# Which experts are rewritten beforehand, where the rewriting runs, and how the first weights of a projection are loaded

## The chip, the cores and the metric

The kernel runs on all 8 cores of one Trainium2 chip. Each core computes one of the 8 sequences of the batch on its own, with its own copy of all weights; the cores exchange nothing. The metric is the device time of the slowest core in microseconds. A core has five engines that follow one queue of instructions each: TensorE (PE, matrix products), VectorE (DVE), ScalarE (ACT), GpSimd (POOL) and SyncE (SP). Transfers are issued by SyncE, ScalarE or GpSimd and carried out by 16 DMA engines of the core, which all queues share. Only GpSimd's transfers can change the type of the data on the way.

## The reference

One layer of a bidirectional encoder on x (8 sequences, 4096 tokens, 1024 channels, float32):

```
h  = rmsnorm(x)
[qA kA vA | qB kB vB | gA gB] = h @ W_in                 (1024 x 5888)
yA = dilated window attention, 3 groups of 4 heads, merged by softmax denominators
yB = 2-D neighbourhood attention, 8 heads
x  = x + W_o( sigmoid(gA) * (yA @ P_A) + sigmoid(gB) * (yB @ P_B) )
h2 = rmsnorm(x)
for each of 16 experts: take the 512 tokens with the highest router probability,
    x[tokens] += gate * ( (silu(h2 @ W_gate) * (h2 @ W_up)) @ W_down )   (each matrix 1024 x 1024)
```

All weights are float32 in memory; the products run in bf16.

## The kernel before

The kernel runs in six stages that share one layout of the on-chip memory.

**Projection** (0 to 737 us). The 32 tiles of x (128 tokens each) are loaded by SyncE into six buffers `xt`, normalised (ScalarE, GpSimd) and transposed by TensorE into `hT`. Beside it, from the fifth step on, TensorE multiplies each new tile with the first three chunks of W_in (256 columns each); an item of this kind is listed by `va_items`. Then the other 20 chunks follow with `hT` complete: `itemsB` lists the items, each eight matrix instructions into one of four PSUM banks `psA`. Kind 'd' and 'n' items are queries and keys, 'v' values, 'g' gates (sigmoid by ScalarE, L608). Results go through seven staging buffers `stg`, each filled by two items and stored by SyncE to `qkT` or `sgT`. Chunks of W_in are loaded in pairs by GpSimd with a cast (`load_wpair`), a pair ahead of its use, one transfer for a pair where its columns adjoin.

**Attention** (to 1070 us): the dilated part, then the neighbourhood part.

**Merge** (1070 to 1395 us). For a block of 512 tokens, 16 halves of outputs (`half_at`) are made by TensorE (P_A, P_B: L1449, L1451), multiplied by the gates on VectorE (`m1`, `m2`: L1381, L1382), added by GpSimd into `mT` (L1327), and then each of its four tiles of 128 tokens goes through W_o (L1434), the residual sum (L1371), the second norm and the router. SyncE loads a tile of x and stores a tile of the output and of h2 for each (L1316, L1311, L1307). The gates of a block are one load of 2048 rows of 1 KB (`load_gates`, `sb_sg<-sgT`), two buffers; from the third block on ScalarE issues them (L1066), once the block before the previous one is done.

**Routing** (to 1476 us), and **experts** (to the end), 45 us each: gathers by GpSimd, W_gate and W_up (L1829, L1835), W_down (L1849), and scatter-adds by GpSimd. The weights of expert x are loaded when expert x - 2 is done with its buffers.

**Rewriting.** Weights of the experts in the list `PRE` are rewritten beforehand as bf16 into `wcv`, in 24 pieces each: a piece is 128 rows of 1024 numbers, read as float32 (512 KB) and written as bf16 (256 KB), one DMA of GpSimd's queue (`convert`). `convert_next(e, n)` issues the next n pieces of a fixed sequence, so where the calls stand sets how many pieces run in which stage: 12 after the norm, then in `B_pool` one each time the sum `due` of the items' paces reaches a threshold, 23 in the dilated part, 42 in the neighbourhood part, and the rest in `E_pool`. SyncE then loads a rewritten expert (6 MB) as it is; an expert outside `PRE` is loaded by GpSimd with a cast (12 MB read). SyncE waits for all pieces before its first load of an expert.

GpSimd's queue thus holds the pieces, the loads of W_in, the gathers and the scatters, in the order of the program.

Of the kernel before, what the change touches and what calls it, by code (L numbers as in the profile page):

```python
# [112 lines left out]
GV_COL = {'qa': 0, 'ka': 1, 'qn': 2, 'kn': 3}  # L113
CW = 256

PRE = [1, 2, 3, 4, 6, 7, 9, 10, 12, 14]

K = 1024

# [10 lines left out]
def build_program():  # L130
# [9 lines left out]
    win_d = din("w_in", [D, 5888])  # L140
# [47 lines left out]
    with ExitStack() as es:  # L188
# [89 lines left out]
        a_ht = sem("a_ht")  # L278
        cs_ld = sem("cs_ld")
        w_ld = sems("w_ld", 2)  # L280
        b_mm = sem("b_mm")
        b_vact = sem("b_vact")
        b_vdve = sem("b_vdve")
# [151 lines left out]
        def load_wpair(e, pr):  # L435

            if pr >= 2:
                e.wait_ge(b_mm, max(chunk_end[2 * pr - 4], chunk_end[2 * pr - 3]))
            own = [ci for ci in (2 * pr, 2 * pr + 1) if ci < len(chunks)]
            if w_one[pr]:  # L440
                col0 = chunks[own[0]][1]
                e.dma_start(out=wbf[pr % 2][:], in_=win_d[:, col0:col0 + 2 * CW].rearrange("(c p) n -> p c n", p=128)).then_inc(w_ld[pr % 2], 16)
            else:
                for ci in own:
                    col0 = chunks[ci][1]
                    e.dma_start(out=wchunk(ci), in_=win_d[:, col0:col0 + CW].rearrange("(c p) n -> p c n", p=128)).then_inc(w_ld[pr % 2], 16)
# [31 lines left out]
        def B_mm_pe(e, i):  # L478

            n, ci, kd, j, tb = itemsB[i]  # L480
            if n == first_of[ci]:
                e.wait_ge(w_ld[ci // 2 % 2], w_landed[ci])
            if n >= 4:
                psA_free(e, n - 4)
            ps = psA[n % 4]
            wb_ = wchunk(ci)
            if kd == 'v':
                tok = v_tokens(n)
                for c in range(8):
                    ins = e.matmul(ps[:, 0:CW], lhsT=tok(hT[:, c, :]), rhs=wb_[:, c, :],  # L490
                                   start=(c == 0), stop=(c == 7))
            else:
                for c in range(8):
                    ins = e.matmul(ps[:], lhsT=wb_[:, c, j * 128:(j + 1) * 128],  # L494
                                   rhs=hT[:, c, tb * 512:(tb + 1) * 512], start=(c == 0), stop=(c == 7))
            ins.then_inc(b_mm, 1)
# [10 lines left out]
        def AB_sp(e):  # L507
            e.dma_start(out=g1[:], in_=g1_d).then_inc(g1_ld, 16)
            e.dma_start(out=gv[:], in_=gv_d).then_inc(g1_ld, 16)
            for t in range(6):  # L510
                if t == 5:
                    e.wait_ge(w_ld[0], w_landed[0])
                load_x(e, t)
            for s in range(NT + 4):
                if s + 6 < NT:
                    load_x(e, s + 6)
                if s == 26:
                    e.dma_start(out=cosT[:], in_=cos_d).then_inc(cs_ld, 16)
                    e.dma_start(out=sinT[:], in_=sin_d).then_inc(cs_ld, 16)
            e.dma_start(out=cst[:], in_=cst_d).then_inc(const_ld, 16)  # L520
            e.dma_start(out=wr[:], in_=wr_d.rearrange("(c p) e -> p c e", p=128)).then_inc(wr_ld, 16)
# [167 lines left out]
        def B_pool(e):  # L689
            load_wpair(e, 2)  # L690
            e.wait_ge(cs_ld, 32)
            due = 0.0
            for i in range(NB1, NB + 3):
                if i < NB:
                    n, ci, kd, j, tb = itemsB[i]
                    if n == first_of[ci] and ci % 2 == 0 and ci // 2 + 1 < (len(chunks) + 1) // 2:
                        load_wpair(e, ci // 2 + 1)
                if NB1 <= i - 2 < NB:
                    n, ci, kd, j, tb = itemsB[i - 2]
                    if kd == 'd':  # L700
                        d = nd[n]
                        e.wait_ge(b_nrm, nq[n])
                        if d > 2:
                            e.wait_ge(b_add, d - 2)
                        e.tensor_tensor(out=t1[d % 2][:], in0=qnb[d % 3][:], in1=cosT[:, tb * 512:(tb + 1) * 512],  # L705
                                        op=ALU.mult).then_inc(b_t1, 1)
                    due += PACE[kd]
                    if due >= 5.3:
                        due -= 5.3
                        e.wait_ge(b_mm, n + 1)  # L710
                        convert_next(e, 1)

# [605 lines left out]
        def E_pool(e):  # L1318
            for u in range(NU):
                q = half_at(u, 2)  # L1320
                if q is not None:
                    tb, j = q // 16, q % 16
                    ob, hf = j // 2, j % 2
                    e.wait_ge(e_m, 2 * (q + 1))
                    if tb >= 2 and j == 0:
                        e.wait_ge(e_px, 8 * (tb - 1))
                    e.tensor_tensor(out=mT[tb % 2][:, ob, hf * 256:(hf + 1) * 256], in0=m1[q % 2][:], in1=m2[q % 2][:],  # L1327
                                    op=ALU.add).then_inc(e_mT, 1)
                    if q % 3 == 0:
                        convert_next(e, 1)  # L1330

        def E_dve(e):
            e.wait_ge(g2_ld, 16)
# [682 lines left out]
```

## Time and profile before

| | us |
|---|---|
| median of 3 runs | 2211.07 (2205.15 to 2245.54) |
| profiled execution, time | 2207.66 |
| profiled execution, span of the slowest core (core 0) | 2206.0 |
| spans of the cores | 2176.1 to 2206.0 |
| TensorE busy on core 0 | 1976.9 (90%) |
| VectorE, ScalarE, GpSimd busy | 986.6, 1001.9, 616.4 |

All times of a trace count from the start of the span of its core, core 0 where none is named. A busy time is the sum of an engine's instructions. "Idle before" is the time in which an engine stood still ahead of an instruction, with what released it. The "DMA share" is the mean share of time in which the 16 DMA engines had a record under way; where records of several queues overlap it can exceed 1. "To landing" is the time from the issue of a transfer until its data is complete. The chain is followed back from the last instruction, at each step to what released it. Queue q0 is GpSimd's, q1 SyncE's, q10 ScalarE's.

### The profile page before, as it was taken

The page shows a single profiled execution, that of the slowest core. Times are in us where ns is not written, and L with a number is a line of the kernel's source. Part 1 is how long each engine was busy: PE and PEld are TensorE (multiplying, and loading weights), DVE is VectorE, ACT ScalarE, POOL GpSimd, SP SyncE. Part 2 cuts the span into 40 slices and gives each one's busy share as a digit, 9 for nine tenths or more (in the row PEclk, how much of TensorE's full clock was granted, in tenths as well). Part 3 has the DMA queues.
Part 4 walks back from the last instruction along what each step waited for, and adds up shares of the span by engine and source line. Part 5 has one row for each costly group of instructions (what it writes and reads, how often), then busy time and mean ns, then how long its engine had stood idle before and what let it go on. Part 6 is the DMA issues. An engine that isn't in the chain of part 4 may idle for free.

```text
span 2206.0 us, 42302 instructions; the slowest of 8 cores (2176.1 to 2206.0 us)
## 1 busy us (share of the span) xinstructions
PE 1976.9 (90%) x14169; PEld 1085.9 (49%) x14169; DVE 986.6 (45%) x1679; ACT 1001.9 (45%) x1742; POOL 616.4 (28%) x706
## 2 busy tenths in 40 slices
PE   6999999999999978777768879559999999999997
PEld 5964444476444545443445546434444444444443
DVE  4558995530000466777745556563232223222210
ACT  5567778843333566876334334312232222322222
POOL 4446662111110101121434433203222131323221
PEclk9999999999999797888989889769999999999999
DMA  9969889997998886899899897656779989899994
GB/s 227 241 106 134 130 127 141 140 148 144 173 158 143 169 206 155 116 174 144 133 218 222 206 227 190 193 103 186 199 189 194 277 140 233 203 210 197 229 175 71
DMA packets 168225, 384.48 MB, mean 174 GB/s; under 512 B 14928, under 2 KB 58064, under 8 KB 157520
## 3 DMA queue, kind: packets, MB, share of 16 engines
q0 software_dynamic: 85856, 170.66, 53.0%
q1 hardware_dynamic: 69776, 198.53, 32.3%
q10 hardware_dynamic: 12384, 12.58, 2.2%
q8 instruction: 121, 1.98, 0.4%
q14 instruction: 88, 0.72, 0.1%
HBM read 401.36 MB, written 163.58 MB: 256 GB/s over the span
## 4 chain that ended last, share of the span: by engine, by line
PE 72%; DVE 8%; DMA 7%; issue 6%; ACT 4%; POOL 2%; DVEq 0%; ACTq 0%; POOLq 0%; SPq 0%
PE ps_psA L494 18%; PE ps_psG L1829 10%; PE ps_psG L1835 10%; PE ps_psG L1849 10%; DMA sb_sg<-sgT 6%; PE ps_psA L490 6%; PE ps_psX L1434 3%; PE ps_yd L903 2%; PE ps_sps L872 2%; POOL sb_t L705 1%; PE ps_psE L1451 1%; DVE sb_stg L679 1%; PE ps_tpG L1797 1%; PE ps_yb L1112 1%; PE ps_msps L587 1%
## 5 line engine op out<-in xcount | busy, mean ns | idle before, releaser
L494 PE MATMUL ps_psA<-sb_hT,sb_wbf 128*128 128x512 bf16 x2304 | 523.3, 379 | 0.0
L494 PEld LDWEIGHTS ps_psA<-sb_hT,sb_wbf 128*128 128x128 bf16 x2304 | 225.0, 98 | 260.6
L1922 DVE TENSOR_TENSOR sb_actT<-sb_sa,ps_psG 128x512 bf16<-128x512 f32 x128 | 88.0, 688 | 467.5 <-PE ps_psG L1835 464.7
L1829 PE MATMUL ps_psG<-sb_xinT,sb_wgu 128*128 128x512 bf16 x1024 | 243.5, 381 | 1.1 <-DVE sb_xinT L1898 1.1
L1835 PE MATMUL ps_psG<-sb_xinT,sb_wgu 128*128 128x512 bf16 x1024 | 242.3, 379 | 0.0
L1849 PE MATMUL ps_psG<-sb_wdn,sb_actT 128*128 128x512 bf16 x1024 | 223.8, 379 | 1.2 <-DVE sb_actT L1922 1.2
L1875 ACT ACTIVATE sb_sa<-ps_psG 128x512 f32<-128x512 f32 x128 | 76.4, 597 | 317.2 <-PE ps_psG L1829 317.2
L1763 POOL DMA_INDIRECT out<-sb_yst,sb_idx_all x64 | 101.4, 1585 | 286.1 <-ACT sb_yst L1887 229.6
L1327 POOL TENSOR_TENSOR sb_mT<-sb_m,sb_m 128x256 bf16<-128x256 f32 x128 | 116.7, 917 | 158.4 <-DVE sb_m L1382 157.9
L1835 PEld LDWEIGHTS ps_psG<-sb_xinT,sb_wgu 128*128 128x128 bf16 x1024 | 100.5, 98 | 121.3 <-issue 1.1
L1829 PEld LDWEIGHTS ps_psG<-sb_xinT,sb_wgu 128*128 128x128 bf16 x1024 | 99.4, 98 | 119.5 <-issue 3.0
L1849 PEld LDWEIGHTS ps_psG<-sb_wdn,sb_actT 128*128 128x128 bf16 x1024 | 99.5, 98 | 118.4 <-issue 1.7
L1887 ACT ACTIVATE sb_yst<-ps_psG,sb_gate_all 128x512 f32<-128x512 f32 x128 | 88.0, 687 | 138.3 <-PE ps_psG L1849 138.3
L962 DVE TENSOR_TENSOR sb_pt<-sb_pt,sb_cstb 128x768 bf16<-128x768 bf16 (+2 forms) x64 | 38.6, 606 | 248.8 <-ACT sb_pt L938 248.5
L490 PE MATMUL ps_psA<-sb_wbf,sb_hT 128*128 128x256 bf16 x1280 | 147.8, 275 | 1.2 <-DVE sb_stg L661 1.1
L608 ACT ACTIVATE sb_stg<-ps_psA 128x512 bf16<-128x512 f32 x128 | 76.3, 597 | 142.3 <-PE ps_psA L494 136.9
L1753 POOL DMA_INDIRECT sb_xg<-h,sb_idx_all x64 | 66.4, 1037 | 260.9 <-DVE sb_idx_all L1702 246.3
L490 PEld LDWEIGHTS ps_psA<-sb_wbf,sb_hT 128*128 128x128 bf16 x1280 | 131.2, 111 | 12.1 <-issue 2.0
L705 POOL TENSOR_TENSOR sb_t<-sb_qnb,sb_cosT 128x512 f32<-128x512 bf16 x96 | 111.9, 1166 | 78.2 <-DVE sb_stg L679 72.6
L1163 ACT ACTIVATE sb_ptn<-ps_spn 128x930 bf16<-128x930 f32 (+8 forms) x128 | 101.7, 818 | 36.7 <-PE ps_spn L1132 36.5
L1434 PE MATMUL ps_psX<-sb_WO,sb_mT 128*128 128x512 bf16 x512 | 117.9, 384 | 0.0
L614 ACT ACTIVATE sb_sqb<-ps_psA 128x512 bf16<-128x512 f32 x160 | 95.5, 597 | 37.6 <-PE ps_psA L494 31.5
(164 smaller groups left out, 3054.0 us busy)
## 6 DMA issues: line engine op xcount, KB each, us to landing
sb_wgu<-wcv SPq DMA_DIRECT2D x40, 1024.0 KB, 13.9
sb_xt<-x SPq DMA_DIRECT2D x64, 512.0 KB, 8.7
wcv<-w_gate POOLq DMA_DIRECT2D x80, 256.0 KB, 10.9
wcv<-w_up POOLq DMA_DIRECT2D x80, 256.0 KB, 11.5
qkT<-sb_stg SPq DMA_DIRECT2D x80, 256.0 KB, 8.8
wcv<-w_down POOLq DMA_DIRECT2D x80, 256.0 KB, 8.4
sb_wdn<-wcv SPq DMA_DIRECT2D x20, 1024.0 KB, 15.8
sgT<-sb_stg SPq DMA_DIRECT2D x64, 256.0 KB, 10.4
```

The costliest lines, as they stand in the source:

```text
L490: ins = e.matmul(ps[:, 0:CW], lhsT=tok(hT[:, c, :]), rhs=wb_[:, c, :], start=(c == 0), stop=(c == 7))
L494: ins = e.matmul(ps[:], lhsT=wb_[:, c, j * 128:(j + 1) * 128], rhs=hT[:, c, tb * 512:(tb + 1) * 512], start=(c == 0), stop=(c == 7))
L614: e.activation(out=sqb[q % 3][:], in_=ps[:], func=AF.Square).then_inc(b_sq, 1)
L705: e.tensor_tensor(out=t1[d % 2][:], in0=qnb[d % 3][:], in1=cosT[:, tb * 512:(tb + 1) * 512], op=ALU.mult).then_inc(b_t1, 1)
L1163: e.activation(out=ptn[G % 6][:, :, 0:w], in_=spn[G % 2][:, :, 0:w], func=AF.Exp, scale=0.125).then_inc(d_exp, 1)
L1327: e.tensor_tensor(out=mT[tb % 2][:, ob, hf * 256:(hf + 1) * 256], in0=m1[q % 2][:], in1=m2[q % 2][:], op=ALU.add).then_inc(e_mT, 1)
L1434: ins = e.matmul(psX[ch][:], lhsT=mT[tb % 2][:, c, a * 128:(a + 1) * 128], rhs=WO[:, c, ch * 512:(ch + 1) * 512], start=(c == 0), stop=(c ...
L1763: e.indirect_dma_start(out=out_d, out_offset=bass.IndirectOffsetOnAxis(ap=idx_all[:, x, sc:sc + 1], axis=0), in_=yst[sc][:], in_offset=Non ...
L1829: ins = e.matmul(pa[:], lhsT=wgu[2 * k_][:, c, fsl], rhs=xT[:, c, :], start=(c == 0), stop=(c == 7))
L1835: ins = e.matmul(pu[:], lhsT=wgu[2 * k_ + 1][:, c, fsl], rhs=xT[:, c, :], start=(c == 0), stop=(c == 7))
L1849: ins = e.matmul(psG[i % 5][:], lhsT=aT[:, fc, sc * 128:(sc + 1) * 128], rhs=wdn[k_][:, fc, ch * 512:(ch + 1) * 512], start=(fc == 0), sto ...
L1887: e.activation(out=yst[sc][:, ch * 512:(ch + 1) * 512], in_=psG[i % 5][:], func=AF.Copy, scale=gate_all[:, x, sc:sc + 1]).then_inc(g_y, 1)
```

## The change

It has four parts. The list `PRE` has nine experts for ten: 3, 6 and 9 leave it, 5 and 8 enter, so experts 0, 3, 6, 9, 11, 13 and 15 are cast when they are loaded. The pieces are now 216 for 240. The threshold of `B_pool` is 4.6 for 5.3, which makes 139 pieces beside the projection for 121. `E_pool` issues no pieces (43 before). And the first pair of chunks of W_in is two transfers with a semaphore each; SyncE holds tiles 4 and 5 of x for the first of them, where it held tile 5 for the pair.

```diff
-PRE = [1, 2, 3, 4, 6, 7, 9, 10, 12, 14]
+PRE = [1, 2, 4, 5, 7, 8, 10, 12, 14]
...
+        w0_ld = sem("w0_ld")
...
         def load_wpair(e, pr):
...
-            if w_one[pr]:
+            if pr == 0:
+                for ci, landed in ((0, w0_ld), (1, w_ld[0])):
+                    col0 = chunks[ci][1]
+                    e.dma_start(out=wchunk(ci), in_=win_d[:, col0:col0 + CW].rearrange("(c p) n -> p c n", p=128)).then_inc(landed, 16)
+            elif w_one[pr]:
...
         def B_mm_pe(e, i):
-            if n == first_of[ci]:
+            if n == first_of[ci] and ci == 0:
+                e.wait_ge(w0_ld, 16)
+            elif n == first_of[ci]:
                 e.wait_ge(w_ld[ci // 2 % 2], w_landed[ci])
...
         def AB_sp(e):
             for t in range(6):
-                if t == 5:
-                    e.wait_ge(w_ld[0], w_landed[0])
+                if t == 4:
+                    e.wait_ge(w0_ld, 16)
                 load_x(e, t)
...
         def B_pool(e):
                     due += PACE[kd]
-                    if due >= 5.3:
-                        due -= 5.3
+                    if due >= 4.6:
+                        due -= 4.6
                         e.wait_ge(b_mm, n + 1)
                         convert_next(e, 1)
...
         def E_pool(e):
-                    if q % 3 == 0:
-                        convert_next(e, 1)
```

GpSimd's queue in the merge, first block of tokens, before (`sb_mT` is the merged block, L230 a piece):

```order
L1327 TENSOR_TENSOR sb_mT_148<-sb_m_177,sb_m_179 128x256
L230 DMA wcv<-w_up 128x1024
L1327 TENSOR_TENSOR sb_mT_148<-sb_m_178,sb_m_180 128x256
L1327 TENSOR_TENSOR sb_mT_148<-sb_m_177,sb_m_179 128x256
L1327 TENSOR_TENSOR sb_mT_148<-sb_m_178,sb_m_180 128x256
L230 DMA wcv<-w_up 128x1024
```

The same place in the change:

```order
L1334 TENSOR_TENSOR sb_mT_148<-sb_m_177,sb_m_179 128x256
L1334 TENSOR_TENSOR sb_mT_148<-sb_m_178,sb_m_180 128x256
L1334 TENSOR_TENSOR sb_mT_148<-sb_m_177,sb_m_179 128x256
L1334 TENSOR_TENSOR sb_mT_148<-sb_m_178,sb_m_180 128x256
L1334 TENSOR_TENSOR sb_mT_148<-sb_m_177,sb_m_179 128x256
```

Every third sum had a piece behind it; now the sums stand alone.

GpSimd's queue in the projection, at its first items of queries, before (`sb_t` is the product with the cosine, one an item):

```order
L705 TENSOR_TENSOR sb_t_91<-sb_qnb_88,sb_cosT 128x512
L705 TENSOR_TENSOR sb_t_90<-sb_qnb_89,sb_cosT 128x512
L705 TENSOR_TENSOR sb_t_91<-sb_qnb_87,sb_cosT 128x512
L230 DMA wcv<-w_up 128x1024
L705 TENSOR_TENSOR sb_t_90<-sb_qnb_88,sb_cosT 128x512
L705 TENSOR_TENSOR sb_t_91<-sb_qnb_89,sb_cosT 128x512
L230 DMA wcv<-w_up 128x1024
```

The same place in the change:

```order
L712 TENSOR_TENSOR sb_t_91<-sb_qnb_88,sb_cosT 128x512
L712 TENSOR_TENSOR sb_t_90<-sb_qnb_89,sb_cosT 128x512
L230 DMA wcv<-w_up 128x1024
L712 TENSOR_TENSOR sb_t_91<-sb_qnb_87,sb_cosT 128x512
L712 TENSOR_TENSOR sb_t_90<-sb_qnb_88,sb_cosT 128x512
L230 DMA wcv<-w_up 128x1024
```

The pieces stand two items apart throughout, where it was now two and now three.

SyncE's queue at the start, tiles of x (`w_ld0` counts the pair of chunks of W_in), before:

```order
L451 DMA sb_xt_55<-x 128x1024
L451 DMA sb_xt_56<-x 128x1024
L451 DMA sb_xt_57<-x 128x1024 [waits w_ld0]
L451 DMA sb_xt_52<-x 128x1024 [waits a_xn]
```

And in the change:

```order
L456 DMA sb_xt_55<-x 128x1024
L456 DMA sb_xt_56<-x 128x1024 [waits w0_ld]
L456 DMA sb_xt_57<-x 128x1024
L456 DMA sb_xt_52<-x 128x1024 [waits a_xn]
```

The wait stands one tile earlier, and is for the first chunk alone.

## Rows read from the trace of the kernel before

**Rows 1.** Spans of the cores (us, TensorE's granted clock), and core 5's wait at L1381 (us, times).

```profile
core 5: 2195.3 us, clock 0.942
...
  DMA sb_sg<-sgT: 36.7, 3
```

**Rows 2.** Stretches of core 0: length, busy times (instructions), PEclk, DMA share, GB/s.

```profile
1080.00:1400.00 320.00, 258.39 (x2082) 167.62 (x2080) 173.70 (x359) 122.59 (x262) 133.11 (x165) 0.92 0.85 204
1145.00:1165.00 20.00, 20.00 (x180) 13.85 (x178) 12.75 (x27) 9.85 (x23) 10.70 (x14) 1.00 0.81 199
```

**Rows 3.** The chain in the merge: start us, us, what.

```profile
1091.86 46.60 DMA sb_sg<-sgT
1142.44 3.46 PE ps_psX L1434 x16
1150.25 3.46 PE ps_psX L1434 x16
...
1172.22 48.92 DMA sb_sg<-sgT
1225.17 4.72 PE ps_psX L1434 x16
...
1255.93 44.20 DMA sb_sg<-sgT
```

**Rows 4.** Waits of 1085 to 1400 us, and VectorE at the first of them.

```profile
DVE sb_m L1381 <- DMA sb_sg<-sgT: 51.7, 3, 19.3
...
1138.63 0.42 DVE L1381 TENSOR_TENSOR sb_m<-ps_psE,sb_sg 128x256 f32<-128x256 f32 x1 [18.04 <-DMA sb_sg<-sgT]
```

**Rows 5.** DMA queues, 1172 to 1202 us (records, MB, share), and landing of L1066's loads.

```profile
q1 hardware_dynamic: 1242, 3.75, 45.8%
q0 software_dynamic: 621, 1.15, 29.3%
q10 hardware_dynamic: 1642, 1.68, 22.9%
...
DMA to landing us min/median/max: 24.5/43.8/53.4
```

**Rows 6.** Projection, 560 to 600 us; landing at L741; the gates' stores of 680 to 720 us.

```profile
560.00:600.00 40.00, 40.00 (x187) 18.09 (x185) 0.00 (x0) 13.72 (x23) 4.13 (x8) 1.00 1.20 159
ACT sb_stg L608 <- DMA sgT<-sb_stg: 5.3, 3, 2.3
DMA to landing us min/median/max: 2.3/8.9/22.8
q0 software_dynamic: 1814, 2.93, 60.8%
q1 hardware_dynamic: 1818, 3.41, 59.1%
sgT<-sb_stg SPq DMA_DIRECT2D x11, 256.0 KB, 4.5
```

**Rows 7.** The start: one row of the chain, ScalarE at tile 5, TensorE's third step.

```profile
2.33 19.57 DMA sb_wbf<-w_in
...
26.48 1.06 ACT L458 ACTIVATE sb_junk<-sb_xt 128x1024 bf16<-128x1024 f32 x1 [5.77 <-DMA sb_xt<-x]
...
33.95 1.91 PE L490 MATMUL ps_psA<-sb_wbf,sb_hT 128*128 128x256 bf16 x16
```

**Rows 8.** Landing of W_in: L442 (pairs), L446 at 36.6 and at 232.8 us (halves).

```profile
DMA to landing us min/median/max: 9.5/21.5/27.7
DMA to landing us min/median/max: 16.4/24.1/31.8
DMA to landing us min/median/max: 9.2/11.7/14.1
```

**Rows 9.** Expert 5: GpSimd's first load, landing of its six loads, its first product.

```profile
1643.03 0.82 POOL L1737 DMA_DIRECT2D sb_wgu<-w_gate  x1 [7.86 <-PE ps_psG L1835]
...
DMA to landing us min/median/max: 12.2/26.4/56.3
...
1703.86 1.89 PE L1829 MATMUL ps_psG<-sb_xinT,sb_wgu 128*128 128x512 bf16 x8
```

## The prediction

> **What bounds the kernel now.** I read the profile from the outside in. First the spans by core and the profiled time: 2207.66 us for the slowest core's span of 2206.0, against a median of 2211.07, so the sum below is made against 2207.66 and its result is a difference that I carry over. The slowest core is what counts, and core 5 is at 2195.3 us with a shorter wait of the kind that matters here [rows 1]. Then the stretches of core 0: in the merge TensorE is busy 258 of 320 us while the DMA engines are at 0.85; in the middle of a block of tokens it is busy 20.00 of 20 us at a granted clock of 1.00 [rows 2]. So the merge has two speeds: TensorE-bound, and stopped. The chain of waits says what stops it: three loads of gates, issued at 1091.86, 1172.22 and 1255.93 us, take 46.6, 48.9 and 44.2 us [rows 3]. The waits give the price: VectorE waits 51.7 us for them in three pieces, the first of 18.04 us [rows 4]. TensorE waits behind VectorE, since the products go through two PSUM banks.
>
> **Why the gate loads are late.** Their need is 1138.63 - 18.04 = 1120.6, 28.7 us after the issue. A load is 2048 rows of 1 KB, 128 for each of 16 engines. In the stretch of the second load one record took 0.229 x 30 x 16 / 1642 = 67 ns on the gates' queue, 177 ns on SyncE's, 227 ns on GpSimd's [rows 5]. One block of tokens lasts 4 x 7.8 = 31.2 us when nothing stops it (the products of W_o are 7.81 us apart, as 1150.25 - 1142.44 in the chain). It needs 19.2 us of SyncE's records (5.24 MB of x, out and h2, at 3.75 MB in 1242 records: 1736 records), 8.6 us of gates, and 9.7 us of conversions (5.33 pieces of 128 rows, 8 for each engine): 37.5 us of work in 31.2. That is more than the engines have; the stalls are the overrun, about once in two blocks.
>
> **Term 1, no pieces in the merge (43 fewer).** Left are 27.8 us of work in 31.2. Beside a steady queue of SyncE (19.2 / 4 = 4.8 us of each 7.8) the gates get 3.0 us of each 7.8, 45 of their 128 records: landing after 7.8 x 128 / 45 = 22.2 us, before the 28.7 at which it is needed. Bounds: alone 8.6 us; with one SyncE record ahead of every gate record 128 x (67 + 177) = 31.2 us. I take 22. The whole wait goes; what is late next is nothing but TensorE itself. With it go the slow restarts, 4.72 us for 16 products where 3.46 is usual [rows 3]; the first restart shows none, so I count it twice, 2.5 us. On core 0 this is -54.2. Core 5 waits 36.7 us for the same loads [rows 1], so -39.2, to 2156.1: it becomes the slowest core (core 0 goes to 2151.8). GpSimd's 43 issues of 0.53 us beside it were off the path, cost nothing and give nothing.
>
> **Term 2, eighteen more pieces beside the projection (139 for 121, one each 4.6 units of pace for 5.3).** They are issued by GpSimd, which waits for TensorE before each, so no engine loses. Their place is the DMA engines. TensorE is busy 40.00 of 40 us at the busiest place, 560 to 600, where the engines' share is 1.20 [rows 6]. Behind it, ScalarE already waits 5.3 us in three pieces for a staging buffer, since stores of gates take up to 22.8 us [rows 6] and seven buffers, each filled by two items of 1.71 us (187 matmuls, eight an item, in 40 us), hold 24. TensorE does not see it: ScalarE is idle 1.1 us of each item and four PSUM banks lie between. With 15% more pieces these waits may triple, to 16 us, most of it taken by that idle time. Bounds: 0, and the price of 18 pieces if the engines were full, 18 x 8 x (214 + 208 ns) = 61 us (both record times from 560 to 600 [rows 6]). I take +1.5, near the lower end, because the row nearest to it is a TensorE without a gap, and because after the last load of w_in the stores are back at 4.5 us [rows 6]: the queue empties. If this cover went, each microsecond of ScalarE's wait beyond some 5 would be TensorE's.
>
> **Term 3, the start.** Now the pair of chunks lands 19.57 us after 2.33, and the sixth x tile, held for it, comes so late that ScalarE is idle 5.77 us [rows 7]. After the change chunk 0 (half the bytes, but again 1024 rows, now of 1 KB) should land near 17; tiles 4 and 5 are issued then and land near 21 and 23, so tile 4 is 2 us later and tile 5 3 us earlier than now. But chunk 1 follows in the same queue, and the two chunks are 2048 rows where the pair was 1024. Chunk 1 is first needed by the third step of products, now at 33.95 us [rows 7]. The nearest rows are the pair that is already loaded as two transfers: beside x tiles 16.4 and 31.8 us, in a quiet stretch 9.2 and 14.1, where a pair as one transfer took 9.5 at best [rows 8]. By 31.8, chunk 1 lands at 34.1 and nothing is gained. Bounds -3.5 and +2 (tile 4 late and chunk 1 late). I take -1.0.
> The Trainium skill ("DMA: Bandwidth & Descriptors", Specifications) puts the smallest transfer that runs at line rate at 512 bytes; the halves write rows of exactly that, so by the page the split costs nothing, chunk 1 would land as the pair does, and the sum would be 2.5 us lower. The quiet stretch disagrees, 14.1 against 9.5 us, and the measurement is used.
>
> **Term 4, nine rewritten experts.** Experts 0, 3, 6, 9, 11, 13 and 15 are now cast on the way in; no two in a row, and 9 to 15 alternate as 11 to 15 do now. For one such expert the loads are issued from 1643.03 on; its first product is at 1703.86, and w_down is needed after 16 groups of eight products, 16 x 1.73 = 28 us, later. The six loads take at most 56.3 us, the last of them issued near 1662.4, so w_down is there at 1719, 12 us before 1731 [rows 9]. Cost 0. Expert 3's loads take the place of a 6 MB read on SyncE's queue; gathers queue behind them as they do now for the others.
>
> **Sum.** Core 5: 2195.3 - 39.2 + 1.5 - 1.0 + 0 = 2156.6; the profiled time lies 1.7 above the span: 2158.3, rounded 2158, 49 below the profiled 2207.66. Against the median of 2211 that is 2.4% less; about 2% is what a measurement of this kernel can tell from no change, and 2% less is 2167.
>
> **The rivals.**
> (a) The gate loads stay a little late: 31.2 us instead of 22, 2.5 us for each of six loads, 15 us, so 2173. For it: even in the stalls, with hardly a piece about, the quickest load took 24.5 us [rows 5]. Against it: then two loads ran at once. Chance 0.18.
> (b) The extra pieces cost a middle price in the projection: store landings grow past 29 us in the 110 us around 560 to 650 and TensorE follows at the stores' pace, some 15% slower there: 16 us, 2173. For it: the waits of 5.3 us. Against it: no gap in TensorE now. Chance 0.10.
> (c) Slower than before: the projection becomes DMA-bound. Mechanism: records of GpSimd's and SyncE's queues alternate, 422 ns for two; stores then land later than seven buffers cover, ScalarE keeps PSUM, TensorE waits. It decides once GpSimd's queue never empties between two loads of w_in. Price 61 us: 2158 - 1.5 + 61 = 2218, slower than 2211 by 0.3%. Against it: by the same count the kernel now has 10.9 x 3.4 + 64 x 0.422 = 64 us of such work in each 55 us of two chunks of gates, and yet TensorE has no gap and the queue empties. Chance 0.05.
> (d) The pieces come earlier but the slowest core is set by pauses elsewhere (the spans of the cores differ by 30 us, the gate waits by less): 10 us more, 2168. Chance 0.07; the forecast keeps 0.60.
>
> **Range and chances.** 2158 is the likeliest case's. It spans 2146 (all of term 3, core 0's gain on every core) to 2167. (a) and (b) lie at 2173 with some 8 us around, and the range takes them in: 2146 to 2182, leaving (c) and tails. Faster by over 2% (below 2167): the forecast's 0.60 and half of (d), less its own tail, 0.61. Slower by over 2% (above 2255): only more than (c), 0.02. Between: 0.37.
>
> **What would show it.** In the profile after: no wait of VectorE for gates, ACT-queue loads landing in 20 to 28 us, products of W_o 7.8 us apart throughout. In the projection: ScalarE's waits for sgT stores below 20 us, TensorE 40 of 40. At the start: the sixth x tile's ScalarE step near 23 us, the third step of products at 32 to 34. In the experts: spacing 45 us throughout. Wrong if gate waits remain over 10 us, if TensorE shows gaps between 540 and 700 us, or if a wait for w_in's second chunk stands at the start.

## The result, and the profile after

The changed kernel takes 2150.12 us (median of 4 runs, 2146.25 to 2151.43), against 2208.23 us for the kernel before beside it. The ratio is 0.9738 (95% interval 0.9714 to 0.9763), 2.6% faster. The profiled execution takes 2151.43 us, where 2158 was forecast. In some executions of every version the cores of one die show a lower granted clock and a longer time; ratios are taken without them, medians are of all executions.

The spans of the changed kernel's cores (us, TensorE's granted clock), and from its page the shares of the chain:

```profile
core 0: 2133.5 us, clock 0.959
core 1: 2141.0 us, clock 0.957
...
core 4: 2149.8 us, clock 0.955
...
core 6: 2147.8 us, clock 0.956
```
```profile
PE 79%; DVE 7%; issue 5%; ACT 4%; DMA 2%; POOL 1%; DVEq 0%; another core or an unknown queue 0%; ACTq 0%; POOLq 0%; SPq 0%
```

The slowest core is now core 4, 56.2 us below the old core 0. The chain consists of transfers for 2% of the span; it was 7%.

**The merge.** Core 4's stretch from 1085 to 1320 us (columns as in [rows 2]), what VectorE and TensorE waited for there, and the DMA queues and landings of the same stretch:

```profile
1085.00:1320.00 235.00, 227.44 (x1866) 151.38 (x1893) 159.71 (x334) 109.89 (x234) 107.72 (x117) 1.00 0.70 214
```
```profile
DVE sb_m L1386 <- PE ps_psE L1456: 37.3, 31, 1.5
DVE sb_x L1376 <- PE ps_psX L1439: 29.1, 33, 1.1
...
PE ps_psE L1454 <- DVE sb_m L1387: 1.9, 4, 0.5
```
```profile
q1 hardware_dynamic: 12240, 37.23, 49.7%
q10 hardware_dynamic: 12384, 12.58, 19.2%
...
sb_xt<-x SPq DMA_DIRECT2D x28, 512.0 KB, 5.9
sb_sg<-sgT ACTq DMA_DIRECT2D x6, 2048.0 KB, 14.3
```

The same loads of gates on core 0 of the kernel before, 1085 to 1400 us:

```profile
sb_sg<-sgT ACTq DMA_DIRECT2D x6, 2048.0 KB, 35.1
```

TensorE is busy 227.4 of 235 us. VectorE's 51.7 us of waits for gates [rows 4] have no row any more; it waits for TensorE, and 4.4 us for ScalarE. A gate load lands after 14.3 us (median of six), where the median of the same six was 35.1 and the three that VectorE waited for took 44 to 49 [rows 3]; the 43.8 of [rows 5] is of eight loads, two of them issued during the attention. The DMA engines' share is 0.70.

**Stage by stage.** The first and last starts of each stage's matrix products give the length of each stage. Mean over the 8 cores, with the lowest and highest in brackets; the second line of the changed kernel is a later execution (z0 below):

| us | 1st product of L501 | projection | to the merge | merge | routing | experts |
|---|---|---|---|---|---|---|
| before | 125.8 | 610.8 (610.7 to 611.0) | 325.6 (312.8 to 334.8) | 312.6 (297.7 to 327.5) | 85.4 | 719.6 (718.9 to 720.1) |
| changed | 125.8 | 613.5 (611.6 to 620.5) | 322.4 (317.6 to 329.3) | 265.7 (265.1 to 266.5) | 83.4 | 720.6 (719.0 to 724.2) |
| changed, again | 124.3 | 611.6 (611.3 to 611.6) | 321.6 (315.9 to 323.9) | 265.6 (264.9 to 266.1) | 83.5 | 719.5 (718.6 to 720.4) |

The merge gives 46.9 us in the mean, and the spread of 30 us between cores in it is gone. All the rest is a few microseconds.

**Where the changed kernel still waits.** In the projection, the waits for a store's landing on core 4, core 0 and core 6 (us, times, longest):

```profile
ACT sb_stg L615 <- DMA sgT<-sb_stg: 15.7, 6, 5.7
PE ps_psA L501 <- ACT sb_stg L615: 2.6, 1, 2.6
```
```profile
ACT sb_stg L615 <- DMA sgT<-sb_stg: 28.1, 10, 4.1
```
```profile
ACT sb_vst L476 <- DMA vn<-sb_vst: 18.9, 5, 6.4
DVE sb_vst L481 <- DMA vn<-sb_vst: 14.3, 4, 6.0
PE ps_psA L497 <- ACT sb_vst L476: 4.8, 2, 3.4
```

ScalarE's waits for `sgT` stores were 5.3 us [rows 6]. On core 0 they are 28.1 us, and its projection is 1.9 us longer than before (612.9 for 611.0); on core 4 they are 15.7 us, and TensorE waits 2.6 us behind them. Core 6 lost 9.6 us (620.5 for 610.9), most of it at another place, the v items between 500 and 530 us, whose staging buffers `vst` were not stored in time. In the experts only core 4 shows a real stop, for a gather:

```profile
2035.94 0.61 PE L1802 MATMUL ps_tpG<-sb_cstb,sb_xg 128*128 128x128 bf16 x8 [4.20 <-DMA sb_xg<-h,sb_idx_all]
```

**The start.** The chain of core 4, the landing of the two halves, ScalarE's fifth and sixth tile, and TensorE:

```profile
2.32 14.21 DMA sb_wbf<-w_in
...
16.61 4.97 DMA sb_xt<-x
```
```profile
DMA to landing us min/median/max: 14.2/15.4/16.6
```
```profile
21.72 1.06 ACT L463 ACTIVATE sb_junk<-sb_xt 128x1024 bf16<-128x1024 f32 x1 [5.03 <-DMA sb_xt<-x]
...
23.39 1.06 ACT L463 ACTIVATE sb_junk<-sb_xt 128x1024 bf16<-128x1024 f32 x1
```
```profile
25.05 1.01 PE L575 MATMUL ps_tp<-sb_cstb,sb_xn 128*128 128x128 bf16 x8 [5.76 <-POOL sb_xn L559]
25.86 3.62 PE L497 MATMUL ps_psA<-sb_wbf,sb_hT 128*128 128x256 bf16 x16
...
31.97 1.91 PE L497 MATMUL ps_psA<-sb_wbf,sb_hT 128*128 128x256 bf16 x16
```

Chunk 0 lands at 16.5 us and chunk 1 at 19.9 (issued at 3.3, 16.6 later). The stop has moved from the sixth tile to the fifth: ScalarE waits 5.03 us for tile 4 where it waited 5.77 for tile 5 on core 0 [rows 7]; the first products start at 25.86 and the third step at 31.97 us, where core 4 of the kernel before had 23.01 and 33.50. Over the 8 cores the third step starts at 33.1 us in the mean, for 33.8. The mean start of L501 is the same 125.8 us.

### The profile page after: what moved, and what is told of

Same layout as the page of the kernel before. It is cut to its first block, busy times and chain, and to the rows that moved or that the text cites. A ratio compares the mean times of both kernels' runs of the same rounds, so it can differ in the third digit from the quotient of the medians.

```text
span 2149.8 us, 42135 instructions; the slowest of 8 cores (2133.5 to 2149.8 us)
## 1 busy us (share of the span) xinstructions
PE 1958.3 (91%) x14007; PEld 1082.3 (50%) x14169; DVE 985.1 (46%) x1679; ACT 1003.1 (47%) x1742; POOL 611.5 (28%) x689
## 4 chain that ended last, share of the span: by engine, by line
PE 79%; DVE 7%; issue 5%; ACT 4%; DMA 2%; POOL 1%; DVEq 0%; another core or an unknown queue 0%; ACTq 0%; POOLq 0%; SPq 0%
PE ps_psA L501 19%; PE ps_psG L1834 10%; PE ps_psG L1840 10%; PE ps_psG L1854 10%; PE ps_psA L497 6%; PE ps_psX L1439 5%; PE ps_psE L1456 2%; PE ps_yd L910 2%; PE ps_sps L879 2%; DMA sgT<-sb_stg 1%; PE ps_psE L1454 1%; PE ps_msps L594 1%; PE ps_tpF L1427 1%; PE ps_tpG L1802 1%; DVE sb_wsum L988 1%
## 5 line engine op out<-in xcount | busy, mean ns | idle before, releaser
L501 PE MATMUL ps_psA<-sb_hT,sb_wbf 128*128 128x512 bf16 x2253 | 520.1, 379 | 5.3 <-ACT sb_stg L615 2.6
L501 PEld LDWEIGHTS ps_psA<-sb_hT,sb_wbf 128*128 128x128 bf16 x2304 | 224.8, 98 | 263.4 <-issue 3.1
L1834 PE MATMUL ps_psG<-sb_xinT,sb_wgu 128*128 128x512 bf16 x991 | 239.1, 380 | 3.3 <-DVE sb_xinT L1903 1.4
L1840 PE MATMUL ps_psG<-sb_xinT,sb_wgu 128*128 128x512 bf16 x1010 | 239.0, 379 | 0.7
L633 ACT ACTIVATE sb_rstd<-sb_lnb 128x512 f32<-128x512 f32 x160 | 101.0, 632 | 23.9 <-ACT sb_lnb L629 0.4
## 6 DMA issues: line engine op xcount, KB each, us to landing
sb_wdn<-wcv SPq DMA_DIRECT2D x18, 1024.0 KB, 19.2
```

The lines of the kernel that those rows point to most:

```text
L633: e.activation(out=rstd[q % 2][:], in_=lnb[q % 2][:], func=AF.Exp, scale=-0.5).then_inc(b_rstd, 1)
L1834: ins = e.matmul(pa[:], lhsT=wgu[2 * k_][:, c, fsl], rhs=xT[:, c, :], start=(c == 0), stop=(c == 7))
L1840: ins = e.matmul(pu[:], lhsT=wgu[2 * k_ + 1][:, c, fsl], rhs=xT[:, c, :], start=(c == 0), stop=(c == 7))
```

## The experiments

The theory under test: the gates were late because SyncE's tiles, the gates and GpSimd's pieces together asked more of the 16 DMA engines than they could do in a block of tokens, and every other part of the change is worth nothing. Rivals: one expert fewer to rewrite, the start, GpSimd's time to issue, the form of the gates' records. Then: how near are the places to which the pieces went to the same fate? (The kernel before issues 42 pieces in the merge: its list of 240 ends one ahead of the 43rd call. x2 adds 43.) Ratios are to the kernel before, run on the same chip. There it took 2199.84 us (x), 2215.51 (y) and 2200.11 (z), so times of different letters are not compared, only ratios and stages.

### x1: the start undone

```diff
-            if pr == 0:
-                for ci, landed in ((0, w0_ld), (1, w_ld[0])):
...
-            elif w_one[pr]:
+            if w_one[pr]:
...
-                if t == 4:
-                    e.wait_ge(w0_ld, 16)
+                if t == 5:
+                    e.wait_ge(w_ld[0], w_landed[0])
```

> The changed kernel with the start of the kernel before: chunks 0 and 1 of w_in as one transfer, SyncE's hold at the sixth x tile. Theory (the gain is the merge's alone; the split of the first load moves work at the start but gives nothing): 2148 to 2152 us, 2150 for the changed kernel, and its first product of the steady projection (L501) starts within 1 us of the changed kernel's mean over the cores, 125.8 us. Rival (the split carries 1.0 us or more, as the prediction had it): 2151 or above, up to 2153.5. Rival (the start is a large part of the gain): above 2160.

2144.39 us, ratio 0.976 (0.9733 to 0.9787), against 0.9738 and, later, 0.9748 for the changed kernel. (The time itself is below the expected 2148 to 2152; here the kernel before is faster too.) First product of L501: 125.4 us in the mean, within 0.4 of the changed kernel, while two executions of that differ by 1.5 us (125.8, 124.3). This run alone can't tell 1 us from nothing. All profiled executions together say a little more: the start of L501 is 124.8 us in the mean of the ten with the split (123.6 to 125.9), and 125.5 in the mean of the four without it (125.2 to 125.9), so the split seems to be worth 0.7 us. That the start is a large part of the gain is ruled out.

### x2: the pieces back in the merge

```diff
+                    if q % 3 == 0:
+                        k = q // 3
+                        n, m, c = k // 24, k % 24 // 8, k % 8
+                        e.dma_start(out=wx_d[n, m, :, c, :], in_=(wg_d, wu_d, wd_d)[m][(0, 3)[n], c * 128:(c + 1) * 128, :]).then_inc(cv_st, 16)
```

> The changed kernel plus 43 pieces of the same size and form in the merge at the places where the kernel before had them; they copy weights of experts 0 and 3 to a scratch tensor that nobody reads. Nine experts, the projection's 139 pieces and the start stay as changed. Theory (the gates were late because the DMA engines had 37.5 us of work in each 31.2 us): the stalls come back whole: gate loads of 44 to 50 us, VectorE waiting 35 to 55 us for them on each core, 2190 to 2205 us. Rival (the gain came from rewriting one expert fewer, or from the start): no more than 5 us above the changed kernel, 2150 to 2155 us. Rival (GpSimd's issue slots): as slow as the theory says; the next kernel tells the two apart.

2190.45 us, ratio 0.9964 (0.9951 to 0.9977): nearly the whole gain is gone with that edit alone. VectorE waits 25.9 to 46.7 us for gates, by core, where 35 to 55 was expected on each. The merge is 294.9 to 316.1 us by core, 305.1 in the mean, and the routing stage is back at 84.9 from 83.4. The wait on the slowest core (7), and the queues of its merge:

```profile
DVE sb_m L1392 <- DMA sb_sg<-sgT: 46.7, 3, 21.4
```
```profile
q1 hardware_dynamic: 12240, 37.23, 43.0%
q0 software_dynamic: 5551, 10.10, 28.8%
q10 hardware_dynamic: 12263, 12.46, 17.0%
```

Nine experts, 139 pieces beside the projection and the start were all as in the changed kernel, so one expert fewer and the start are out as causes. It ends 0.4% below the kernel before, not at it; the merge is 7.5 us shorter than before's in the mean. Why is open (core by core the two merges overlap).

### x3: issues without traffic

```diff
+                    if q % 3 == 0:
+                        e.dma_start(out=tiny_d[q // 3], in_=wg_d[0, 16 * (q // 3):16 * (q // 3) + 16, 0:64]).then_inc(cv_st, 16)
```

> The changed kernel plus 43 transfers in the merge at the same places, but of 16 rows of 64 elements (4 KB read) instead of 128 rows of 4 KB. GpSimd issues as often as before, the traffic is 1/128. Theory (bytes and records on the DMA engines): 2149 to 2153 us, no wait of VectorE for gates, W_o products 7.8 us apart. Rival (what hurt was GpSimd's 0.53 us for each issue between two additions, 43 x 0.53 = 22.8 us, or the sharing of its queue): 2165 to 2195 us, with TensorE waiting for GpSimd's sums (mT) instead of VectorE waiting for gates.

Median 2188.78 us, ratio 0.9755 (0.9719 to 0.979); merge 265.9 us (265.3 to 266.5), profiled span 2143.9 us. VectorE does now wait 10.9 us for GpSimd's sums, and for no gates:

```profile
DVE sb_x L1380 <- PE ps_psX L1443: 29.1, 33, 1.1
DVE sb_m L1390 <- PE ps_psE L1460: 25.9, 25, 1.5
DVE sb_m L1390 <- POOL sb_mT L1336: 10.9, 9, 1.5
```

The merge is as long as without them (265.7), so that wait cost TensorE nothing. The issues are free here; the traffic is the cost.

### y1: half the pieces back

The edit of x2 with `q % 6` for `q % 3` (22 pieces).

> The changed kernel plus 22 pieces in the merge, one each six sixteenths of a block where the kernel before had one each three. 43 added pieces lengthened the merge from 265.6 to 295 to 316 us by core, 39 us in the mean. Theory (the stalls are the overrun of the DMA engines): 27.8 + 2.67 x 8 x 0.227 = 32.6 us of work in 31.2 us, an overrun of 1.4 where the full dose has 6.3, so 39 x 1.4 / 6.3 = 9 us and as little as none: a merge of 266 to 278 us on each core, ratio to the kernel before 0.974 to 0.980. Rival (each piece delays the merge by a fixed 39 / 43 = 0.9 us): 286 us, ratio 0.983 to 0.986.

2148.84 us, ratio 0.9727 (0.9681 to 0.9773); merge 266.3 us in the mean, 271.7 on core 3, the worst, with one wait of 4.9 us for gates. In the merge half the pieces cost 0.6 us, the other half 38.8. A fixed price for each piece is ruled out. Queues of core 4, 1085 to 1320 us, and the gates' landing:

```profile
q1 hardware_dynamic: 12240, 37.23, 49.1%
q10 hardware_dynamic: 12384, 12.58, 20.4%
q0 software_dynamic: 2935, 5.32, 14.9%
...
sb_sg<-sgT ACTq DMA_DIRECT2D x6, 2048.0 KB, 23.9
```

The same rows give the times of a record. Changed: 0.497 x 235 x 16 / 12240 = 153 ns for SyncE's and 58 for the gates'. Half: 151, 62, and 191 for a piece's. Full (x2, 275 us): 155, 61 and 228. The prediction had read 177, 67 and 227 in the 30 most crowded us [rows 5]. With these a block's work (108.5 of SyncE's records for each engine, 128 of gates, 21.3 or 42.7 of pieces) is 16.6 + 7.4 = 24.0 us with no pieces, 16.4 + 7.9 + 4.1 = 28.4 with half, 16.8 + 7.8 + 9.7 = 34.3 with all, in 31.2 us. The line is crossed between half and all, as the merges say. The gates show it from their side: at half the dose they land later (23.9 us for 14.3), but most still ahead of the 28.7 us after which they are needed. The expectation, with the older record times, had an overrun of 1.4 us at half where there is none. The count has a limit: the times of records of several queues overlap, and beside the projection the same sum stood at 1.20 with TensorE at 40.00 of 40 us [rows 6]. That it turns at the length of a block is shown for the merge alone.

### y2: gates in records of 16 KB, the pieces where they were

```diff
-    sgT_d = dscr("sgT", [2048, S], BF16)
+    sgT_d = dscr("sgT", [8, 128, 16, 512], BF16)
...
-                        in_=sgT_d[:, tb * 512:(tb + 1) * 512].rearrange("(o p) t -> p o t", p=128)).then_inc(sg_ld[tb % 2], 16)
+                        in_=sgT_d[tb]).then_inc(sg_ld[tb % 2], 16)
```

> The kernel before, with its 43 pieces in the merge, but the scratch tensor of the gates laid out so that one load reads 16 KB in a row for each of 128 partitions (it read 2048 rows of 1 KB); the stores of gates in the projection write rows of 1 KB where they wrote 2 KB. Bytes are the same everywhere. Theory A (the engines have more work than time, so something must come late whatever its form): stalls of 30 us or more remain in the merge, at the gates or at x and out, ratio above 0.988. Theory B (the overrun falls on whichever queue has most records to put through in turns; given large records the gates pass, and the lateness falls on the pieces, for which nobody waits): gate loads below 25 us, merge near 266 us, ratio 0.974 to 0.980; the projection's stores may cost up to 3 us. The prediction's model contains both, the overrun and the turns, and did not tell them apart.

The gates' stores in the projection changed with the layout (rows of 1 KB for 2 KB); the projection is 612.2 us, 1.3 more than before.

2185.44 us, ratio 0.9887 (0.9826 to 0.9948); merge 293.4 us in the mean (282.2 to 308.3). No wait for gates is left, and yet VectorE stops. Core 6, the slowest, its merge:

```profile
DVE sb_x L1373 <- DMA sb_xt<-x: 49.8, 8, 11.8
...
ACT sb_h2b L1485 <- DMA h<-sb_h2b: 18.7, 3, 8.9
```
```profile
out<-sb_x SPq DMA_DIRECT2D x30, 512.0 KB, 22.8
sb_xt<-x SPq DMA_DIRECT2D x28, 512.0 KB, 29.4
sb_sg<-sgT ACTq DMA_DIRECT2D x5, 2048.0 KB, 19.7
```

The gates land in 19.7 us now, and it is SyncE's tiles that come late: 29.4 us for a tile of x, where the changed kernel has 5.9. Theory A holds for the larger part: with the pieces in place most of the stall stays whatever the form of the gates' records, and falls on other transfers. Its bound of 0.988 was met narrowly, and the interval reaches below it. The merge did become 19.2 us shorter than before's and 11.7 shorter than x2's, of the 46.9 that the change gives, so the form is worth something: here late tiles cost less than late gates.

### x4: all ten experts, all pieces of the merge moved to the projection

```diff
-                    if due >= 5.3:
-                        due -= 5.3
+                    if due >= TH:
+                        due -= TH
...
-                    if q % 3 == 0:
-                        convert_next(e, 1)
```

(`TH` is 3.9, which makes 164 pieces.)

> The kernel before with its ten rewritten experts and its start, but with all 43 pieces of the merge moved beside the projection (164 there, one each 3.9 units of pace). Theory (only the place counts, the number of experts does not; the projection has a little room left): the merge as in the changed kernel; 25 pieces more than the changed kernel has beside the projection add ScalarE waits for stores (15.7 us on the slowest core there, up to 37.8 on others), so 3 to 12 us more than it: 2153 to 2162 us. Rival (nine experts are themselves worth something in the last stage): above 2165 us with the loss in the experts. Rival (the projection has no room, each piece costs its records, 25 x 8 x 0.422 = 84 us): 2200 us or more, TensorE with gaps between 540 and 700 us.

2191.72 us, ratio 0.9975 (0.9956 to 0.9995): a miss of the expected 3 to 12 us. The merge is as in the changed kernel (265.6 us), the experts too (719.8), but the projection takes 636.4 us in the mean (630.8 to 646.4), and the stretch to the merge 330.7. So the gain went into the projection (24.8 us more than z0's) and the stretch behind it (9.1 more), between the expected 3 to 12 us and the rival's 84. Where in it: core 4, 430 to 540 us, then what it waited for from 130 to 800 us, then the landings from 430 to 540 us:

```profile
430.00:540.00 110.00, 90.69 (x650) 64.79 (x647) 32.73 (x102) 39.18 (x81) 12.82 (x25) 0.94 0.99 138
```
```profile
ACT sb_vst L471 <- DMA vn<-sb_vst: 44.6, 8, 13.0
DVE sb_vst L476 <- DMA vn<-sb_vst: 39.7, 7, 12.9
ACT sb_stg L608 <- DMA sgT<-sb_stg: 25.7, 11, 5.8
```
```profile
vn<-sb_vst SPq DMA_DIRECT2D x13, 256.0 KB, 24.8
qkT<-sb_stg SPq DMA_DIRECT2D x9, 256.0 KB, 18.6
```

TensorE is busy 90.7 of 110 us there (108.5 in the changed kernel). The first place to fail is the v items: they are short (0.9 units of pace for 1.8 and more), and their stores are of 512-byte rows; which of the two counts was not tried. The end of the overrun reaches further: core 1 waits 23.8 us for its first `kD`. The projection's edge lies between 139 and 164 pieces; 25 pieces cost 24.8 us there, where the 18 of the change went with 0.8 (611.6 for 610.8) or, in the execution that the result was profiled in, 2.7. Over seven profiled executions with 139 pieces (the changed kernel twice, x1, x2, x3, y1, z2) the projection is 612.4 us in the mean, 1.6 more than before. The edge does not show in the DMA share: from 430 to 540 us core 4 has 0.99 here, and 1.05 in the changed kernel.

### y3: eight experts rewritten

```diff
-PRE = [1, 2, 4, 5, 7, 8, 10, 12, 14]
+PRE = [1, 3, 5, 7, 9, 11, 13, 15]
```

(and a threshold of 5.59, which makes 115 pieces beside the projection)

> The changed kernel with eight experts rewritten (the odd ones) and 115 pieces beside the projection in place of 139; the even experts are cast on the way in, so that the last stage alternates from end to end. Theory (the projection is at its floor of 611.5 us on an undisturbed core and pays only where stores come late; the experts' loads have slack): projection 611.5 us on every core, last stage 719 to 724 us: 0 to 6 us faster than the changed kernel, ratio 0.971 to 0.974. Rival (the queue of GpSimd in the last stage is the next bound: gathers behind cast loads, 4.2 us once on core 4 in the changed kernel): one such wait or more on each core, last stage 724 to 735 us, ratio 0.976 to 0.981.

There is no ratio; the four timed runs lay between 2182.96 and 2300.95 us. The profiled span is 2181.3 us, and the stages tell: projection 610.9 us on every core, as expected; experts 749.0 us in the mean (744.7 to 756.7), worse than even the rival's 735. The first place is the scatter of the first expert. Core 4, a step of the chain, then waits of the last stage (us, times, longest):

```profile
1479.44 45.84 DMA out<-sb_yst,sb_idx_all
```
```profile
PE ps_psG L1855 <- ACT sb_yst L1893: 17.3, 1, 17.3
PE ps_tpG L1803 <- DMA sb_xg<-h,sb_idx_all: 11.0, 8, 3.7
...
POOL out L1769 <- DMA out<-sb_yst,sb_idx_all: 78.4, 5, 31.3
```

GpSimd's program issues the gather and four cast loads of expert x + 2 ahead of the scatter of expert x. The index of expert 2 is ready only at 1466 us, so with expert 2 cast its loads stand right ahead of expert 0's scatter, which then takes 45.8 us; ScalarE cannot refill `yst`, and TensorE stands 17.3 us. From there on gathers are late by 1 to 4 us again and again. That 2 is cast next to 0 is new; in the changed kernel 0 and 3 are cast, and the alternation comes only at 9 to 15. This cause is read from the trace; a version with the scatter ahead of the loads was not run.

### y4: more pieces beside the first attention

```diff
-            for w in range(3, NWIN, 2):
+            for w in range(3, NWIN):
```

(and a threshold of 5.49, which makes 117 pieces beside the projection)

> The changed kernel with 22 pieces moved from the projection (117 left) to the first attention (a piece each window, 45, for each second window, 23). Theory (both places have room at these doses): projection 611.5 us on every core, attention stages unchanged at 318 to 329 us, ratio 0.971 to 0.976. Rival (loads of q and k in the attention come late behind the pieces, as where the projection was given 164 pieces, where one core waited 23.8 us for its first k): the stretch from the projection's last product to the merge's first grows by 5 to 20 us, ratio 0.978 or above.

The timed runs lay between 2185.91 and 2333.05 us, again without a ratio. The profiled span is 2189.7 us; projection 611.5 us, but 366.4 us to the merge (360.5 to 370.3), 44 more than in the changed kernel for 22 pieces. TensorE on core 0:

```profile
PE ps_sps L880 <- DMA sb_kD<-qkT: 32.5, 1, 32.5
...
PE ps_spn L1140 <- DMA sb_k2b<-qkT: 14.2, 1, 14.2
```

32.5 + 14.2 = 46.7 us, the difference on that core (369.1 us, for 322.0 in z0 below). The rival holds, and more strongly than it said.

### z0 to z3: is there anything left in placing the pieces?

z0 is the changed kernel again. z1 moves 22 of its pieces from the projection into the merge (`if q % 6 == 0: convert_next(e, 1)`, threshold 5.49). z2 has the same 22 in the merge but takes them from the first attention. z3 is z1 with `'v': 0.0` in `PACE` and a threshold of 5.0.

> The changed kernel itself, beside the three that follow, on the same chip: ratio to the kernel before 0.971 to 0.977. It is the base for the other three.

> The changed kernel with 22 of its real pieces moved from the projection (117 left of 139) into the merge, one each six sixteenths of a block. The half dose left the merge at 265.6 us on six of eight cores and 271.7 on the worst; the projection's floor is 611.5 us, and with 139 pieces single cores lost 6 to 9 us there. Theory (each place below its capacity costs nothing): projection 611.5 us on every core, merge 266 to 272, slowest core 0 to 7 us below the changed kernel's, ratio to it 0.997 to 1.000. Rival (the half dose is at the edge, and stalls of 5 us per core come often): 1 to 6 us slower than the changed kernel.

> The changed kernel with 22 pieces in the merge as in the kernel ahead of this one, but taken from the first attention (none left there of 23; one more at the start), the projection keeping its 139. 22 pieces added to the first attention cost 30 to 50 us. Theory (a cliff: below it TensorE waits for no load there, so taking pieces away gives nothing): stretch from projection to merge 315 to 329 us as before, the projection's losses of up to 9 us on single cores stay, ratio to the changed kernel 0.998 to 1.003. Rival (the cost is proportional, 45 / 22 = 2 us for each piece): 40 us shorter stretches, ratio 0.98.

> As the kernel with 22 pieces in the merge and 117 beside the projection, but none of the 117 beside the 64 short items of v chunks (vn), whose 512-byte-row stores came late on core 6 of the changed kernel; the others come one each 5.0 units of pace for 5.49. Theory (at 117 pieces the v items are no longer short of anything): within 1 us of the kernel without this edit. Rival (the v items are the first place that fails, even at 117): no wait for vn stores here, up to 5 us faster than the kernel without this edit.

| | median us | ratio to before | projection | to the merge | merge |
|---|---|---|---|---|---|
| z0 | 2144.38 | 0.9748 (0.9719 to 0.9777) | 611.6 | 321.6 | 265.6 |
| z1 | 2145.38 | 0.9750 (0.9716 to 0.9783) | 611.4 | 321.9 | 266.3 |
| z2 | 2149.00 | 0.9769 (0.9740 to 0.9799) | 612.7 | 326.9 | 266.3 |
| z3 | 2145.66 | 0.9750 (0.9720 to 0.9779) | 611.4 | 322.3 | 265.7 |

All four are the same within their intervals. z1 wins nothing, since the projection of z0 has no loss to save; the losses of 5 to 10 us on single cores (one core in the profile of the result, one in x3, three in y1, where the mean was 613.9) do not come each time. z2 shows that pieces taken away below the edge give nothing: with none for 23 beside the first attention the stretch is not shorter (326.9 for 321.6), where 22 added cost 44 us. z3's v items were short of nothing at 117 pieces. No version tried beats the changed kernel.

What sets the slowest core now is mostly the stretch to the merge: over the 48 cores of the changed kernel, x1 and z0 to z3, its length and the sum of all stages have a correlation of 0.83. Cores 2 and 1 of z0 there (columns as before):

```profile
735.00:1050.00 315.00, 252.92 (x3739) 145.44 (x3736) 236.58 (x350) 237.07 (x326) 43.70 (x83) 0.85 0.88 169
```
```profile
735.00:1060.00 325.00, 258.54 (x3750) 148.95 (x3749) 236.97 (x350) 238.28 (x327) 43.69 (x83) 0.82 0.88 162
```

The work of the other engines is the same to 1.2 us and the DMA share too; TensorE's granted clock is 0.85 and 0.82, between the two levels of 1.2 and 2.4 GHz. Over the 64 cores of eight executions (before, changed, x1, x2, z0 to z3) the correlation of that stretch's length with its mean granted clock is -0.70. Whether the lower clock makes the stretch longer or goes with the same waits that do, and what decides on which core it is lower, was not tried.

## Why the prediction was right, and where it was not

The forecast was 2158 us (range 2146 to 2182), and 2150.12 was measured. The mechanism of term 1 carried it, and its price came out near the reckoned one. That the slowest core came 7 us below the forecast is in the main how the attention fell out on single cores, which is chance. By its steps:

- **Term 1.** Shown. Core 0's merge shrank by 320.8 - 265.1 = 55.7 us, forecast 54.2; core 5's by 42.1, forecast 39.2. x2 brings the stalls back with the pieces alone, x3 shows that it is not the issues, y1 that it is a threshold, y2 that most of it stays when the gates' records are large. Mis-sized inside it: the gates' landing, 22 us forecast and 14.3 measured. The record times had been read in 30 us of a stall, 177 and 67 ns; without pieces they are 153 and 58. By the same formula that gives 16.6 / 4 = 4.2 us of each 7.8 for SyncE, 3.6 for gates, 62 records of them, 16 us. The sign "loads landing in 20 to 28 us" failed on the good side, and rival (a), 31.2 us, is refuted. The restarts, 2.5 us, are nearer 4 by core 0's sum (55.7 less 51.7).
- **Term 2.** +1.5 us was forecast; over seven executions the mean is +1.6. It is +0.8 in z0 (611.6 for 610.8), of which 0.6 need not come from the pieces, as z1 with only 117 has 611.4; in the profiled execution it is 2.7, core 4 by 3.5, core 6 by 9.6. TensorE is busy 39.84 of 40 us from 560 to 600 on core 4, as forecast (40). The sign "ScalarE's waits below 20 us" failed: 28.1 us on core 0, where the projection grew by 1.9, so the cover by ScalarE's idle time was even better than said. What the step overlooked is the v items, which fail ahead of the gates' stores. Rival (c), the DMA-bound projection, had the right mechanism and the wrong edge: it is not reached with 18 pieces more, and is with 43 (x4); its price was too high, 61 us for 18 pieces, where 25 beyond the edge cost 24.8.
- **Term 3.** Forecast -1.0, measured 0.0 between the first profiles and -0.7 between ten executions with the split and four without (x1). Tile 5 at 23.39 and the third step at 31.97 are where they were put, but the step for chunk 1 failed: 34.1 us forecast, 19.9 measured. Two halves of a pair, issued 1.0 us apart, landed 3.4 us apart, and both ahead of the 21.9 at which the pair did [rows 7]. The trace after does not show what the rows of loads in two halves [rows 8] led the prediction to fear. The Trainium skill ("DMA: Bandwidth & Descriptors", Specifications) gives 512 bytes as the smallest transfer at line rate, and the trace agrees as far as it goes: chunk 1, with rows of that size, lands no later than the pair did. The loads before and after are not quite alike, since tile 4 is no longer loaded beside the chunks. Holding tile 4 starts the first products 2.6 us later (25.86 us, for 23.29 on the same core of x1), yet the third step comes 2.6 us earlier (31.97 for 34.60).
- **Term 4.** Forecast 0. Mean 0 in z0, 1.0 in the first profile, with 4.2 us on core 4 for one gather at 2036 us, where cast and rewritten experts alternate. The slack of the loads, 12 us, was reckoned for W_down, and no wait for it shows; but it is not the nearest limit. That is, by the trace of y3, the order of GpSimd's queue.
- **Not in the sum.** The routing stage became 2.0 us shorter, and in x2 it went back by 1.5. It is 84.9 to 85.4 us in the three versions with all these pieces in the merge (before, x2, y2) and 81.4 to 83.8 in the eleven other profiles, which fits last pieces that run into it.
- **The slowest core.** Forecast core 5 at 2156.6; it was core 4 at 2149.8, and core 5 came to 2139.0. Core 5's 56.3 us are -2.8 at the start, +1.0 in the projection, -10.4 in the stretch to the merge, -42.1 in the merge, -2.4 in the routing and +1.3 in the experts, with 0.9 at the end. The sum had carried over the -10.4, which goes with the attention's clock and changes from execution to execution, as fixed. That it fell this way is luck, not a saving of the change. Without it core 5 would stand at 2149.4, 7.2 below the forecast: 2.9 more from the merge, 2.4 from the routing, 1.8 at the start, the rest small. Core 4, by the same sum, would have been forecast at 2183.2 - 32.1 - 2.5 + 0.5 = 2149.1, and came to 2149.8; that so close a hit is partly luck shows in its parts, 3.5 us more in the projection and 4.8 more in the experts against 3.3 less in the routing and 2.0 less at the start. On which core a later execution is slowest, this view can't tell.

## What to carry to other kernels

In this kernel background traffic had a threshold at each stage, not a price: below it a piece cost next to nothing, above it 1.0 us (x4), 1.8 (x2 over y1) or 2.0 (y4), where its records take 1.8 us of each engine (8 x 228 ns). So count the work of all queues against the length of the stage (24.0, 28.4 and 34.3 us in 31.2 in the merge), with record times from a stretch that is not itself stalled. The count is a guide and not the edge itself: the projection ran without a gap at a share of 1.20 and lost time at 0.99. Look at every stage that receives the moved work, its short items first. When moving transfers on a queue, also read what stands behind them in the program: in y3 a scatter behind four cast loads took 45.8 us to land.

## What the hardware showed beyond that

Crowding fell on the records of one queue: a piece's took 191 ns at half the dose (y1) and 228 at the full one (x2), while SyncE's hardly changed (151 to 155 ns) and the gates' neither (58 to 62). Given rows of 16 KB instead of 1 KB, the gates' queue passed the others: 19.7 us for a load beside all the pieces (y2), while SyncE's tiles of x went from 10.8 (x2) to 29.4 us. With equal bytes, the size of records decided here who waits.
